# Page products and page values of the sample attention at later steps of a head pair in the prompt's stick-breaking attention

## The diff under test

From the third group on, products, their sums (one step after a product) and value products stand at other steps of the pair. The first two groups stay. What is computed, the loads and the buffers are the same; the waits in the code follow the groups.

```diff
-PROD_AT = (0, 3, 5, 8, 10, 12, 15, 17)
-VALUES_AT = (3, 5, 7, 9, 11, 13, 15, 17)
+PROD_AT = (0, 3, 8, 10, 12, 14, 16, 18)
+VALUES_AT = (3, 5, 10, 12, 14, 16, 17, 18)
 CLIP_AT, MASK_AT, COLUMNS_AT, SUFFIX_AT, SUMS_AT = 19, 19, 20, 21, 22
 PREP_AT = (6, 13)
 VALUES_IN_AT = (13, 17)
```

## The program it belongs to

```python
def stick_breaking_block(q, k, v, bias, q_pos, k_pos):
    z = (jnp.einsum('bqhd,bkhd->bhqk', q, k).astype(jnp.float32) * (SB_HEAD_DIM ** -0.5)
         + bias.astype(jnp.float32)[None, :, None, None])
    mask = k_pos[None, :] < q_pos[:, None]
    log_keep = jnp.where(mask, jax.nn.log_sigmoid(-z), 0.0)
    between = lax.cumsum(log_keep, axis=3, reverse=True) - log_keep
    a = jnp.where(mask, jnp.exp(jax.nn.log_sigmoid(z) + between), 0.0)
    return jnp.einsum('bhqk,bkhd->bqhd', a.astype(v.dtype), v)
...
    past_k = cache_sb_k[:, page_table].reshape(N_AB, n_seq, n_pages * PAGE_SIZE, SB_HEADS, SB_HEAD_DIM)
    past_v = cache_sb_v[:, page_table].reshape(N_AB, n_seq, n_pages * PAGE_SIZE, SB_HEADS, SB_HEAD_DIM)
```

## The kernel as it stood

| what | value |
|---|---|
| time before, median of 3 runs (lowest, highest) | 3111.43 us (3108.52, 3114.39) |
| profiled execution: time, span | 3111.76 us, 3110.1 us |
| granted PE clock over the span | 0.946 of full speed |
| busy over the span: PE, DVE, ACT, POOL | 2768.4, 1510.1, 920.2, 700.6 us |

### Its profile

How to read it: one execution, slowest core, us unless ns; L and a number is a source line. 1 busy time by engine, 2 the same in 40 slices (tenths; PEclk the granted TensorE clock), 3 DMA queues, 4 the chain that set the end, 5 groups by cost and what they waited for, 6 DMA issues and landing times. The chain is left out here.

```text
span 3110.1 us, 46098 instructions
## 1 busy us (share of the span) xinstructions
PE 2768.4 (89%) x17223; PEld 2427.4 (78%) x17223; DVE 1510.1 (49%) x2284; ACT 920.2 (30%) x1619; POOL 700.6 (23%) x640
## 2 busy tenths in 40 slices
PE   7999999777876888889888999999979998999888
PEld 7998888543433787789857999999966778999668
DVE  5366777687455676344143512111117874250533
ACT  5311111465765101133133310001114443231331
POOL 0001222275560222122002213000006632220020
PEclk9999999898987899889999999999989998999999
DMA  7477999766432410241463122222238883313551
GB/s 266 140 251 280 346 330 335 233 198 202 131 105 101 132 41 19 89 129 66 153 230 123 62 96 106 95 84 102 88 119 263 269 275 131 100 53 125 204 169 62
DMA packets 277470, 489.89 MB, mean 158 GB/s; under 512 B 42425, under 2 KB 147514, under 8 KB 276930
## 3 DMA queue, kind: packets, MB, share of 16 engines
q1 hardware_dynamic: 257986, 420.66, 40.5%
q0 software_dynamic: 15120, 51.46, 4.8%
q10 hardware_dynamic: 4176, 15.32, 1.2%
HBM read 378.83 MB, written 112.78 MB: 158 GB/s over the span
## 5 line engine op out<-in xcount | busy, mean ns | idle before, releaser
L604 PE MATMUL ps<-in_hi,w_halves 128*128 128x344 f32 x1536 | 499.1, 325 | 42.1 <-DVE in_lo L543 35.3
L606 PE MATMUL ps<-in_hi,w_halves 128*128 128x344 f32 x1536 | 494.3, 322 | 0.0
L605 PE MATMUL ps<-in_lo,w_halves 128*128 128x344 f32 x1536 | 493.8, 321 | 0.0
L604 PEld LDWEIGHTS ps<-in_hi,w_halves 128*128 128x128 f32 x1536 | 292.5, 190 | 45.6 <-DVE in_lo L543 36.0
L411 POOL TENSOR_TENSOR w_halves<-w_raw,w_halves 128x1024 fp32r<-128x1024 f32 x60 | 147.2, 2455 | 738.1 <-ACT w_halves L473 738.1
L307 PE MATMUL ps<-in_hi,w_halves 128*128 128x344 f32 x960 | 307.8, 321 | 4.9 <-DVE w_halves L272 4.9
L308 PE MATMUL ps<-in_lo,w_halves 128*128 128x344 f32 x960 | 307.2, 320 | 0.0
L309 PE MATMUL ps<-in_hi,w_halves 128*128 128x344 f32 x960 | 307.1, 320 | 0.0
L605 PEld LDWEIGHTS ps<-in_lo,w_halves 128*128 128x128 f32 x1536 | 291.9, 190 | 1.1
L606 PEld LDWEIGHTS ps<-in_hi,w_halves 128*128 128x128 f32 x1536 | 292.0, 190 | 0.0
L1664 PE MATMUL ps<-in_hi,wv_hi 128*128 128x344 f32 x696 | 228.6, 328 | 2.0 <-DVE wv_lo L1512 2.0
(11 more groups left out here) (379 smaller groups left out, 5721.7 us busy)
## 6 DMA issues: line engine op xcount, KB each, us to landing
k_pages<-in_cache_k SPq DMA_DIRECT2D x256, 256.0 KB, 4.5
v_pages<-in_cache_v POOLq DMA_DIRECT2D x160, 256.0 KB, 5.2
v_pages<-in_cache_v SPq DMA_DIRECT2D x96, 256.0 KB, 3.0
w_raw<-in_w_c SPq DMA_DIRECT2D x48, 512.0 KB, 4.3
in_raw<-og SPq DMA_DIRECT2D x120, 172.0 KB, 3.5
cc<-stage SPq DMA_DIRECT2D x40, 516.0 KB, 2.7
kq_raw<-in_w_mem SPq DMA_DIRECT2D x32, 512.0 KB, 3.9
w_words<-in_mem_k SPq DMA_DIRECT2D x16, 1024.0 KB, 6.0
```

The costliest lines, as they stand in the source:

```text
L604: pe.matmul(acc(n), w_hi[:, t, a:b], h, start=(kt == 0), stop=False)
L605: pe.matmul(acc(n), w_hi[:, t, a:b], l, start=False, stop=False)
L606: last = pe.matmul(acc(n), w_lo[:, t, a:b], h, start=False, stop=(kt == KT - 1))
```

## A guess before measuring

The prediction took DVE to bound pairs 0 and 1, and PE to meet the same wait in pair 2. Gains of 3.5 + 3.5 + 4.5 = 11.5 us gave 3100 us, between 3092 and 3109.

## Measured

The edit hardly moved the run time (-0.45%).

The changed kernel takes 3098.40 us (median of 6 runs, 3094.68 to 3100.86) against 3112.91 us before (median of 6, 3108.52 to 3115.07): a ratio of 0.9955, 95% interval 0.9943 to 0.9967. Its profiled execution has a span of 3099.2 us (3110.1 before), at a granted PE clock of 0.948.

A forecast was written before the change was run, and what follows sets the result against it.

The forecast's parts named there:

- The wait: Late group 2 pages idle DVE 9.96 and 10.13 us (pairs 0, 1), PE 8.02 us (pair 2); later steps fill it.
- What holds the pages back: SP's issue of group 2, at 696.44 behind the next pair's loads, hangs on the first product; the change keeps this.
- The sum: Gains over the stage's pairs 0, 1 and 2, pair 3 untouched: 11.5 us in all, to 3100 us.
- The sizes: Gains of 3.5 us each in pairs 0 and 1, capped by SP's nearly pauseless issue, and 4.5 us in pair 2.
- The later places: Values packed into steps 16 to 18 of pair 2, whose pages may be late: a cost of 1 us.
- The two lists: Pairs 0 and 1 counted by page products, 3.5 us each; pair 2, without products, by value products, 4.5 us.
- The way to the other side: Packed last groups wait for buffers at steps 16 to 18, 6 us times three: 3118 us; chance of slower 0.04.

## Review

### Why the prediction was right in its time, and where a step of it was wrong

The pages of a pair come in eight groups of four, numbered 0 to 7, and the attention stage is the stretch of the four pairs. The measured outcome, 14.5 us faster by the medians, comes from the 12.06 us by which this stage shrank (325.48 to 313.42 us), and its cause is when page groups are used against when they arrive. SP issues the pages in order, one group in 4.4 us. The kernel before used group 2 long before it landed: DVE stood 9.96 and 10.13 us in pairs 0 and 1, PE 8.02 us in pair 2. With the new steps these waits are 2.55 us, 2.58 us and none, and the later groups stand late enough that little of it returns. Neither part does it alone: with a smaller early move alone (the product of group 2 at step 7 and its values at step 9, groups 3 to 5 at most one step later, groups 6 and 7 in place) the stage was 1.5 us shorter, with groups 5 to 7 alone at their new steps 7.4 us longer, with the whole change 12.06 us shorter.

Why group 2 lands late differs from pair to pair. In pair 0 SP issues it without a pause behind ten other loads (the gate, eight of keys and queries, the values), and the DMA engines are full while it comes in, from 602.78 to 612.83 us (share 1.03 by the profile). In pairs 1 and 2 the store of the pair before stands ahead of these loads, and SP waits for it until DVE has made `gated` at step 2: 14.9 us in pair 1 and 21.3 us in pair 2. During the wait in pair 1 the DMA engines move next to nothing (share 0.01 from 676 to 689 us). Pair 1 of the kernel before, SP's wait, `gated`, the store, and the engines in the stretch ahead of it (columns of the last line: us, busy us of PE, PEld, DVE, ACT, POOL with counts, PE clock, DMA share, GB/s):

```profile
SPq L746 <- DVE gated L927: 14.9, 1, 14.9
```

```profile
688.20 0.68 DVE L927 TENSOR_TENSOR gated<-ps,gate 128x512 f32<-128x512 f32 x1
688.90 0.33 SPq L746 DMA_DIRECT2D og<-gated  x1
```

```profile
676.00:689.00 13.00, 10.61 (x44) 6.46 (x43) 10.24 (x19) 7.92 (x20) 7.19 (x10) 0.88 0.01 2
```

The change leaves this as it is (12.1 us in pair 1 after); no run put the store behind the pages of group 2.

- The wait. The prediction named DVE as the engine that sets pairs 0 and 1, with one wait for the pages of group 2, and the same wait on PE in pair 2. The waits were read rightly: the product of group 2 in pair 0 starts at 612.84 us after and started at 612.83 before. The pages came no earlier; steps 6 to 8 ran inside the wait.
- What holds the pages back: this reading was wrong. The prediction hung the issue of group 2 on the first product of the pair. In pair 0 that product ended at 589.53 us, and SP, issuing all the while, came to group 2 at 602.78; in pair 1 it ended at 683.92, and SP stood before the store until 688.90. The sum did not use it, since the pages come at the same time in either kernel.
- The sizes. It gave 3.5, 3.5 and 4.5 us to pairs 0, 1 and 2; the traces show 3.51, 2.93 and 4.97 us. It capped pairs 0 and 1 below the work that goes into the wait because SP's issue of the later pages has no slack. That was right: with the values of a group fetched by one DMA from neighbouring pages instead of four DMAs through the page table, the same bytes, the changed kernel's stage fell from 313.42 to 302.94 us, and PE's waits of 3.76 and 4.60 us for the last values went.
- A page on it: the Trainium skill, "Perfetto Trace Analysis", section "What 'DMA-bound' means", counts the issuing engine's sequencer among the things that a kernel can be bound on, seen as a track of solid DMA slices. The trace agrees from group 2 on in pairs 0 and 1: SP's page issues follow each other at 4.4 to 4.8 us, of which 3.6 to 4.0 us are the DMA slices, with 0.3 us of waits for buffers.
- The later places: this step was wrong. The prediction gave the gain to steps run inside the one wait, and entered the new places of groups 5 to 7 only as a cost, 1 us in pair 2. That cost came (PE waits 1.04 us for the last values of pair 2), but later places are also a part of the gain. With the smaller early move DVE's waits for keys fell from 20.1 to 6.9 us, and PE then waited 14.4 us (3.35 us before) for values in pairs 0 and 1, for one group after another from group 4 on, in pair 0 9 us apart; pair 2 won nothing (70.37 against 70.42 us). With values fetched by one DMA a group the same early move won 11.9 us, and the places of the change 9.3 us more. No run separates the last groups from the further step or steps that groups 2 to 4 move in the change.
- Luck in the sum. That 11.5 us were forecast and the stage fell by 12.06 owes something to luck: by the same reasoning the smaller early move alone should have won 8 to 10 us, and it won 1.5.
- The two lists: the prediction counted pairs 0 and 1 by the products and pair 2 by the values. They are tied by SP's queue. With the value products alone moved the stage was 6.9 us longer, and keys stood behind values that waited for a buffer; with the products alone moved it was 4.9 us longer: PE then stood at the values of group 2, 7.33 us in pair 0, and DVE behind PE.
- The way to the other side, packed last groups that wait at steps 16 to 18 for 6 us a pair, was real but smaller: PE waits there 3.76, 4.60 and 1.04 us in pairs 0, 1 and 2, and pairs 0 and 1 are still 3.51 and 2.93 us shorter with them.
- The rest of the medians' 14.5 us: the stage of the profiled executions gives 12.06 us; the remaining 2.4 us are within the spread of the executions, about 6 us for either kernel, and were not traced.

What stays open: of the 9.3 us that the places of the change give over the smaller early move when values come by one DMA a group, the part in pair 2 (2.3 us) was not taken apart, and DVE's shorter busy time in pairs 0 and 1 (3.8 us) was read, not tested. In pair 2 the granted clock rose from 0.90 to 0.97 as the wait went; how much of the 4.97 us is the clock's was not separated. Whether the store or the transfers at the start of a pair, moved out of the way, would bring group 2 sooner was not tried.

### What to carry to other kernels

A transfer that a queue issues in order has a timetable; write down when each group can arrive, and put each use at the first step that the compute reaches after that, for the whole row of groups and not only for the one with the long wait. Shrinking the longest wait alone can leave the time where it was: here, with a smaller move of the early groups alone, 13 us of waits went from one engine and 1.5 us from the stage. Where two streams share one issuing queue, move their uses together, or a buffer held longer by one delays the other; and look, stretch by stretch, whether the issue, the bytes or a wait of the queue itself sets the timetable: here it was the issue for the later groups, full DMA engines ahead of group 2 in pair 0, and a store in front of the loads in pairs 1 and 2.

### What the runs showed of the hardware

SP mostly needed 3.63 us to issue four DMAs of 256 KB whose addresses come from the page table, and 0.39 to 0.44 us for one of 1 MB at a fixed address; a few of these in pairs 0 and 1 took 0.69 to 1.68 us, all in stretches in which the DMA share was 1.03 or more. With the 1 MB loads in place of the small ones the rate in pair 0 of the changed kernel rose from 251 to 284 GB/s.

DVE's products of page keys (both inputs in SBUF) sometimes take 2.68 to 3.38 us instead of 2.28, and it is POOL that they meet: in pairs 0 and 1 of the changed kernel all five of these began while POOL was inside an instruction. POOL's and DVE's timelines of the changed kernel in pair 0:

```profile
652.93 1.28 POOL L1125 TENSOR_TENSOR softplus_lo<-softplus,softplus_hi 128x512 fp32r<-128x512 f32 x1 [1.39 <-PE ps L820]
654.17 3.31 POOL L1119 TENSOR_TENSOR later_blocks<-later_blocks,softplus 128x512 f32<-128x512 f32 x1
```

```profile
653.26 3.10 DVE L937 TENSOR_TENSOR prod<-k_pages,q_rows 128x2048 f32<-128x2048 f32 x1 [0.72 <-DMA k_pages<-in_cache_k]
```

The product starts at 653.26, while POOL's first instruction runs until 654.21, and takes 3.10 us; POOL's next, of a kind that takes 1.27 us at 658.98, takes 3.31 us and ends at 657.48, 1.1 us after the product. The times fit two engines that take turns for whole instructions. The Trainium skill, "SBUF — State Buffer", section "SBUF: two separate sides", says that a VectorE operation with two inputs from SBUF and a GpSimd operation hold a shared port pair as an exclusive lock; the trace agrees in these three rows.

The value product of group 2 in pair 2 took 1.94 us before, right after PE had stood for 8.02 us, and 1.06 us after, without that wait. In the 6.2 us from 799.79 before, the granted clock was 0.55, close to the lower of its two levels (1.2 of 2.4 GHz); in the 12 us from 794.00 after, it was 1.00, the higher. Over pair 2 it rose from 0.90 to 0.97.
